# A mixture of experts regrouped by the number of their tokens: two on all tokens, four tiles of 128 slots, three of 64 slots in two column groups

### Which function is being tuned?

```python
def moe_swiglu(h, router_w, w1, w3, w2):
    ...
    logits = jnp.einsum('td,de->te', t, router_w).astype(jnp.float32)
    top_vals, top_idx = lax.top_k(logits, TOP_K)          # TOP_K = 2
    top_w = jax.nn.softmax(top_vals, axis=-1)
    gates = jnp.sum(jax.nn.one_hot(top_idx, N_EXPERTS, dtype=jnp.float32) * top_w[..., None], axis=1)
    ...
    for e in range(N_EXPERTS):                            # 8
        a = t @ w1[e]                                     # 256 x 1024 @ 1024 x 2816
        b = t @ w3[e]
        out = out + gates[:, e:e + 1] * ((jax.nn.silu(a) * b) @ w2[e])
```

### Which lines change?

The experts are ranked by the number of their tokens.

- The first two ("dense") work on all 256 tokens, without slots, in 2 x 11 steps like those of the dense network of layer 0. DVE multiplies their results by each token's gate and adds them (`add_dense`).
- Positions 2 to 5 are tiles of 128 slots ("broad"), like before, but with single banks for `up`, and with `down` one chunk behind `up` rather than two.
- Positions 6 and 7, and one more for an expert whose tokens don't fit (`POSITION`, `extra_i`), are tiles of 64 slots ("slim"). They take the pages as loaded, in plain f32, without `top` and `rest`. Two products run in the two halves of the columns of TensorE's array, one for each half of the output columns. Their 18 chunks lie between the dense steps (`SLIM_OF`: six steps of every seven).
- SyncE loads no expert's page before DVE has the ranking (`which_on`); it reads each expert's number at run time.
- ACT and DVE go ahead with splitting as far as six pages beyond the present one, as long as the places needed are free (`ahead`).
- `route` has fewer and wider operations; DVE makes `slot_of` for each job, two buffers in turn, where GpSimd did.
- Gathers multiply the whole f32 of `htok` by `slot_of`, two times 8 products of two records each, where four groups of eight fp32r products stood.

The new constants, SyncE's order of the first experts, the dense steps, the slim parts and the order on TensorE:

```diff
-OVER = 3
-TILES = EXPERTS + OVER
 CHUNKS = 6
 BLOCKS = (4, 4, 4, 4, 4, 2)
+DENSE = 2 * STEPS
+SLIM_OF = {7 * n + 2 + c: 6 * n + c for n in range(3) for c in range(CHUNKS)}
+SLIM_ENDS = (8, 15)
+BROAD = 4
+POSITION = (6, None, 7, 2, 3, 4, 5)
+JOBS = len(POSITION)
+            def experts():
+                sp.wait_ge(S["which_on"], 1)
+                dense = slim = broad = None
+                for p in range(DENSE):
+                    before = dense
+                    if p % STEPS == 0:
+                        dense = weights(number(which_i[0:1, p // STEPS:p // STEPS + 1]))
+                    f = 256 * (p % STEPS)
+                    for part in range(2):
+                        job, c = divmod(i, CHUNKS)
+                        if c == 0 and job == 1:
+                            sp.wait_ge(S["extra_on"], 1)
+                        if c == 0:
+                            s = POSITION[job]
+                            slim = weights(number(extra_i[0:1, 0:1] if s is None else which_i[0:1, s:s + 1]))
+                        up_pages(("s", i), c, slim)
+                        if c:
+                            down_pages(("s", i - 1), c - 1, slim)
+                    if p in SLIM_ENDS:
+                        down_pages(("s", CHUNKS * (p // 7) - 1), CHUNKS - 1, slim)
+                    if p:
+                        dense_down(p - 1, dense if p % STEPS else before)
+                for j in range(BROAD):
+                def up_dense(p):
+                    if p:
+                        pe.wait_ge(S["m_hid"], UP["d", p - 1] + 1)
+                    else:
+                        pe.wait_ge(S["hT_parted"], part_of_h(3))
+                    for part in range(2):
+                        w = both(expert_page("d", p, part), 256)
+                        for c in range(2):
+                            for k in range(KD):
+                                mm = three(two(psG[:, 0, part, T * c:T * c + T]), [v[:, k, P * c:P * c + P] for v in w],
+                                           [v[:, :, k, :] for v in (x_top, hT_rest)], k == 0, k == KD - 1)
+                        mm.then_inc(used, 1)
+                        if part == 0:
+                            within_dense(p)
+
+                def down_dense(p):
...
+                def down_dense(p):
+                    w = both(expert_page("d", p, 2), D)
+                    pe.wait_ge(S["m_part"], SPLIT_UP["d", p] + 1)
+                    if p == STEPS:
+                        pe.wait_ge(S["m_dadd"], 4)
+                    for h in range(TH):
+                        for q in range(2):
+                            for k in range(2):
+                                mm = three(psX[:, 2 * h + q, :], [v[:, p % 2, k, P * h:P * h + P] for v in d_parts],
+                                           [v[:, k, W * q:W * q + W] for v in w], p % STEPS == 0 and k == 0,
+                                           p % STEPS == STEPS - 1 and k == 1)
...
+                def up_slim(i):
+                    job, c = divmod(i, CHUNKS)
+                    n = slim_width(i)
+                    to = bank(2, "m_hid", UP["s", i] + 1)
+                    per = 4 if BLOCKS[c] == 4 else KD
                     for part in range(2):
                         for g in range(KD // per):
...
+                            w = whole(expert_page("s", i, part) + g, 2 * n)
                             for kk in range(per):
                                 k = per * g + kk
...
+                                for q in range(2):
+                                    mm = pe.matmul(to[64 * q:64 * q + 64, T * part:T * part + n], g_slim[:, k, 64 * q:64 * q + 64],
+                                                   w[:, kk, n * q:n * q + n], start=k == 0, stop=k == KD - 1)
+                            mm.then_inc(used, 1)
...
+                def down_slim(i):
+                    job, c = divmod(i, CHUNKS)
+                    pe.wait_ge(S["m_top"], UP["s", i] + 1)
+                    if c == 0 and job:
+                        pe.wait_ge(S["m_ypart"], job)
+                    for g in range(BLOCKS[c] // 2):
+                        w = whole(expert_page("s", i, 2) + g, D)
+                        for kk in range(2):
+                            f = 2 * g + kk
+                            q, b = divmod(f, slim_width(i) // P)
+                            for half in range(2):
+                                mm = pe.matmul(slim_out[64 * half:64 * half + 64, :], e_hidT[:, b, 64 * q:64 * q + 64],
+                                               w[:, kk, W * half:W * half + W], start=c == 0 and f == 0,
+                                               stop=c == CHUNKS - 1 and f == BLOCKS[c] - 1)
+                        mm.then_inc(used, 1)
...
+                def within_dense(p):
+
+                    if p in (0, 8, 15):
+                        gather(p // 7, 0, 2)
+                    if p == 1:
+                        turn_back(0, 2)
+                    if 9 <= p < 13 or 16 <= p < 20:
+                        scatter(p // 16, (p - 9) % 7, 2)
+                    if p >= 20:
+                        gather(3, p - 20, 2)
+
+                def within_tile(j, c):
+                    if c in (2, 3):
+                        scatter(2 + j, 2 * c - 3, 3)
+                    if c in (4, 5) and j + 1 < BROAD:
+                        gather(4 + j, c - 4, 3)
+
+                for p in range(DENSE):
+                    i = SLIM_OF.get(p)
+                    up_dense(p)
+                    if p in (0, 8, 15):
+                        gather(p // 7, 1, 2)
+                    if i is not None:
+                        up_slim(i)
+                        if i % CHUNKS:
+                            down_slim(i - 1)
+                    if p in SLIM_ENDS:
+                        down_slim(CHUNKS * (p // 7) - 1)
+                    if p:
+                        down_dense(p - 1)
+                    if i is not None:
+                        turn_slim(i)
+                    if p in SLIM_ENDS:
+                        turn_back(p // 7, 2)
+                hold[3] = ("m_ypart", 3)
+                for j in range(BROAD):
+                    for c in range(CHUNKS):
+                        up_tile(j, c)
+                        if c in (1, 2):
+                            scatter(2 + j, 2 * c - 2, 3)
+                        if c == 3:
+                            turn_back(3 + j, 3)
+                        if (j, c) == (0, 0):
+                            down_slim(3 * CHUNKS - 1)
+                            down_dense(DENSE - 1)
+                        elif c:
+                            down_tile(j, c - 1)
+                        else:
+                            down_tile(j - 1, CHUNKS - 1)
+                        turn_tile(j, c)
+                down_tile(BROAD - 1, CHUNKS - 1)
+                hold[0] = hold[1] = ("m_hid", UP["t", BROAD - 1, CHUNKS - 1] + 1)
                 for n in range(4):
-                    scatter(TILES - 1, n)
+                    scatter(JOBS - 1, n, n)
 
             def bank_free(l, i):
```

The ranking on DVE, and how far ACT and DVE go ahead in splitting:

```diff
+                step(dve.scalar_tensor_tensor(out=load_of, in0=psX[:, 2, 0:EXPERTS], scalar=8.0, in1=numbers, op0=ALU.mult, op1=ALU.add))
+                step(dve.max(out=sorted_of, in_=load_of))
+                step(dve.max_index(out=which_i[:], in_max=sorted_of, in_values=load_of), "which_on")
...
+                def ahead(n):
+
+                    while state[0] < min(n + TOP_SLOTS - 1, n0 + EXPERT_PAGES) and max(PG.top_free[state[0]], PG.free[state[0]]) < n:
```

More of the change, by code:

```diff
@@ L140, in __init__ @@
     def __init__(self):
-        self.slot, self.land, self.free, self.top, self.top_free, self.part = [], [], [], [], [], []
+        self.slot, self.land, self.free, self.top, self.top_free, self.part, self.split = [], [], [], [], [], [], []
         self.first = {}
@@ L146, in __init__, with phase @@
         self.parts = 0
-    def phase(self, name, count, split=True, slots=NP, tops=tuple(range(TOPS))):
+    def phase(self, name, count, split=True, slots=NP, tops=tuple(range(TOPS)), whole=()):
         n0 = len(self.slot)
@@ L153, in phase @@
         top_places = sorted(tops, key=lambda u: self.top_emptied[u])
+        turn = 0
         for k in range(count):
-            p, u = places[k % slots], top_places[k % len(tops)]
+            p, u = places[k % slots], top_places[turn % len(tops)]
+            parted = split and k not in whole
             self.landings[p] += 16
@@ L174, in pages_of_program @@
         else:
-            PG.phase("experts", TILES * PAGES_FFN, slots=SLOTS, tops=range(TOP_SLOTS))
+            PG.phase("experts", EXPERT_PAGES, slots=SLOTS, tops=range(TOP_SLOTS), whole=WHOLE)
     for l in range(2):
@@ new lines, in number, with up_pages @@
+            def number(at):
+                return sp.value_load(at, min_val=0, max_val=EXPERTS - 1)
+            def up_pages(key, c, w):
+                for part in range(2):
```

(34 more changed lines are left out.)

777 lines of the change are left out of this document (426 added, 351 removed).

### Where does the old version spend its time?

The page is one execution under the profiler, slowest core; times in us unless marked ns, Lnnn a source line. Parts: engine busy times, 40 slices in busy tenths (PEclk is TensorE's granted clock), DMA queues, the critical chain, the costliest instruction groups (busy, mean ns, idle before and its releaser), DMA issues.

```text
span 2741.3 us, 39811 instructions
## 1 busy us (share of the span) xinstructions
PE 2643.4 (96%) x16922; PEld 2345.2 (86%) x16922; DVE 1987.0 (72%) x1889; ACT 1609.6 (59%) x1501; POOL 36.6 (1%) x42
## 2 busy tenths in 40 slices
PE   6999999999998999999999999999799999899998
PEld 6999899898997888888888888888678898788997
DVE  5766654557667988888888898898654867556766
ACT  4554443354554777777777777777545555546454
POOL 0000000000002100000000000000000000000000
PEclk8999999999998999999999999999999999999999
DMA  7544455555445999999999999999555324455232
GB/s 195 183 155 153 153 173 185 175 175 179 154 147 187 374 343 345 362 347 345 357 354 342 345 365 341 350 365 341 197 171 167 110 98 152 161 177 176 82 119 97
DMA packets 335680, 630.22 MB, mean 230 GB/s; under 512 B 28624, under 2 KB 101648, under 8 KB 335504
## 3 DMA queue, kind: packets, MB, share of 16 engines
q1 hardware_dynamic: 334528, 625.58, 66.6%
q10 hardware_dynamic: 976, 2.10, 0.2%
HBM read 626.59 MB, written 1.05 MB: 229 GB/s over the span
## 4 chain that ended last, share of the span: by engine, by line
PE 92%; DVE 3%; ACT 2%; SPq 1%; issue 1%; DMA 0%; DVEq 0%; ACTq 0%
PE psG L619 65%; PE psX L619 16%; PE psG L1153 2%; PE psX L863 1%; PE psX L1084 1%; SPq L458 1%; DVE ring_rest L1948 1%; PE psX L898 1%; PE psG L1130 1%; PE psX L731 1%; ACT tops L1283 1%; PE psX L1114 0%; PE psX L753 0%; PE psX L608 0%; PE psX L1035 0%
## 5 line engine op out<-in xcount | busy, mean ns | idle before, releaser
L1948 DVE TENSOR_TENSOR ring_rest<-ring,tops 128x2048 fp32r<-128x2048 f32 (+1 forms) x303 | 690.3, 2288 | 292.2 <-ACT tops L1283 288.7
L1283 ACT ACTIVATE tops<-ring 128x2048 fp32r<-128x2048 f32 (+1 forms) x303 | 576.0, 1910 | 223.1 <-PE psG L619 203.3
L619 PE MATMUL psG<-hT_top,ring_rest 128*128 128x256 f32 x1632 | 467.3, 286 | 0.0
L619 PE MATMUL psG<-hT_top,tops 128*128 128x256 f32 x1376 | 401.0, 291 | 18.2 <-DVE ring_rest L1948 11.6
L619 PE MATMUL psG<-hT_rest,tops 128*128 128x256 f32 x1376 | 394.3, 287 | 0.0
L1948 DVE TENSOR_TENSOR ring_rest<-ring,tops_more 128x2048 fp32r<-128x2048 f32 x143 | 326.6, 2290 | 36.8 <-ACT tops_more L1283 34.2
L619 PEld LDWEIGHTS psG<-hT_top,ring_rest 128*128 128x128 f32 x1632 | 318.6, 195 | 0.0
L1283 ACT ACTIVATE tops_more<-ring 128x2048 fp32r<-128x2048 f32 x143 | 272.7, 1915 | 55.3 <-PE psG L619 38.3
L619 PEld LDWEIGHTS psG<-hT_top,tops 128*128 128x128 f32 x1376 | 268.6, 195 | 24.0 <-ACT arena L1283 11.1
L619 PEld LDWEIGHTS psG<-hT_rest,tops 128*128 128x128 f32 x1376 | 268.9, 195 | 0.3
L1283 ACT ACTIVATE arena<-psG 128x512 f32<-128x512 f32 (+2 forms) x144 | 95.9, 666 | 263.1 <-PE psG L619 174.9
(11 more groups left out here) (426 smaller groups left out, 5305.0 us busy)
## 6 DMA issues: line engine op xcount, KB each, us to landing
ring<-in_expert_w_dram SPq DMA_DIRECT2D x219, 1024.0 KB, 5.4
arena<-in_expert_w_dram SPq DMA_DIRECT2D x144, 1024.0 KB, 5.3
ring<-in_w_in_dram SPq DMA_DIRECT2D x136, 1024.0 KB, 5.2
ring<-in_dense_w_dram SPq DMA_DIRECT2D x33, 1024.0 KB, 5.2
ring<-in_w_out_dram SPq DMA_DIRECT2D x16, 1024.0 KB, 5.1
ring<-in_w_up_dram SPq DMA_DIRECT2D x12, 1024.0 KB, 5.0
ring<-in_w_proj_conv_dram SPq DMA_DIRECT2D x8, 1024.0 KB, 5.0
ring<-in_w_proj_hgrn_dram SPq DMA_DIRECT2D x8, 1024.0 KB, 5.1
```

The costliest lines, as they stand in the source:

```text
L619: mm = pe.matmul(dst, left[a], right[c], start=start and n == 0, stop=stop and n == 2)
L1283: act.activation(dst, src, func, **kw).then_inc(S[name], 1)
L1948: dve.tensor_tensor(part_of_page(rest_of(p), cols), part_of_page(raw(p), cols), part_of_page(top_of(PG.top[n]).bitcast(F32), cols), ALU.su ...
```

### How fast was the old version?

| what | value |
|---|---|
| three executions | 2734.96, 2734.99, 2737.26 us, median 2734.99 |
| the profiled execution | 2743.05 us, its span 2741.3 us |
| TensorE busy | 2643.4 us, 96% |
| DVE, ACT busy | 1987.0 us (72%), 1609.6 us (59%) |
| read from memory | 626.59 MB, 229 GB/s over the span |
| mean granted clock of TensorE | 0.978 |

### What was expected?

TensorE was taken as the bound of the expert stage, loads just behind. 874 + 964.2 + 5.5 + 2.5 = 1846.2 against 1962.9 for its end, 116.7 us less: 2735.0 - 116.7 = 2618.3, rounded 2619; range 2608 to 2652.

### Faster or slower?

Change in run time: -3.9%.

The changed kernel takes 2627.26 us in the median of four runs (2626.48 to 2628.07), the kernel before 2734.97 beside it: a ratio of 0.9605, 95% interval 0.9588 to 0.9621. That is 107.7 us less, where 116 (2735 to 2619) were forecast. The range forecast, 2608 to 2652, holds it. Its profiled execution took 2628.07 us, the span is 2626.4.

The account below looks back on a forecast made before the run.

Parts of the forecast that it names:

- What bounds it: Expert stage: TensorE sets the pace, the loads a hair behind (97 of 98.9 us in a tile before the change).
- The case that the loads bind: Rival for the expert stage: loads take 895 us from 864, end at 1759, before 1846; chance 0.01.
- The overlap of the column groups: Slim tiles: the second column group is free, so three tiles take 169.1 us, 6.8 up and 3.4 down a step.
- no overlap: Rival for the slim tiles: groups run one after the other, 169.1 us on top, 2788 in all; chance 0.05.
- Dense steps, broad tiles: Dense: 22 steps of 11.51 + 5.47 us, 373.6 us; four broad tiles of 93.1 us, 372.4 us.
- Entering and leaving column groups: Slim parts: 18 entered and left at 0.17 us of TensorE idle each, 6.1 us.
- Scatters: Scattering results: two products of 0.23 us, four a job, six jobs before the last, 11 us.
- Gathers: Gathering tokens in f32: 3.4 us a job, seven jobs, 24 us.
- Joints: Places between stage parts where TensorE might stall, not priced one by one: 2.5 us in all.
- The head: Stage start: ranking at about 863, page landing 5 us after issue, first product at 874; 5.5 us lost by the second step.
- Late pages and gates: Rival: splits and loads come late, up to about 2650 to 2655 us, middle at 2640; chance 0.15.
- The start of the sum: Stage times from the before-kernel's profiled execution, 8 us above the median; 116.7 us less taken from the 2735.0 median.

Follow-up runs that it names:

- e3: Changed kernel with only one narrow pair of products (64 moving columns) left for each slim page, all loads kept; 2580.11 us.
- e8: Changed kernel with the expert pages in a ring of 7 places instead of 10; 2642.93 us.
- e2: Changed kernel without the second column group's products in the slim tiles, loads kept; 2625.63 us.
- e5: Changed kernel with both products of each slim pair sent to the first column group; 2797.59 us.
- e1: Changed kernel with, for each slim page, all products of one column group, then all of the other, instead of turns; 2653.28 us.
- e6: Changed kernel with all 16 first products of a slim chunk for one column group, then all 16 for the other; 2727.34 us.
- e9: Changed kernel with slim first products in blocks of two products (four records) for each column group by turns; 2626.67 us.

### Why the prediction came out as it did

The forecast (2619, from a sum of 2618.3) is 8 us below the measured 2627; its range holds it. The mechanism was right, the sizes were mostly right, and these were off:

- **What bounds it.** Right. TensorE is busy without a gap in both long stretches. The loads as the next limit were not what e3 met: the limit 47 us below is the place of the splits, for which the forecast had no term. The case that the loads bind (1759 for the end of the stage, 87 us ahead of TensorE) was not reached by any run; e8 shows only that they need more than seven places. I had put a DMA share near 1 only in the groups of four slim steps; it is 0.93 there (from 1129 to 1201), and 0.99 in the broad tiles. Nine pages at 2.94 us are 26.5 of the 27.9 us of such a step, where I had 27.4 of 27.8.
- **The overlap of the column groups.** Right: 7.06 and 3.43 us, with e2 (free) and e5 (170 us if they share a group; 169.1 was my price for no overlap, and 2797.6 stands where 2788 was named). The step from 128 to 512 columns changed nothing.
- **Dense steps, broad tiles.** 11.51 us as forecast; a broad tile with its job is 98.84 us, where my terms give 93.1 + 3.4 + 0.6 + 1.8 = 98.9.
- **Entering and leaving column groups.** Mis-sized: 36 x 0.17 = 6.1. The rows show 7.06 - 6.83 = 0.23 at each entry and 5.71 - 5.47 = 0.24 at each exit, 18 x 0.47 = 8.5. And three parts were not counted: the last second products of each slim job stand by themselves between full products (1081.80, 1269.04 and 1455.68), where they take 1.87 instead of 1.71 us and the full ones behind them 5.67 or 5.71 instead of 5.47, 1.1 us for the three. Together 9.6, which is 3.5 more.
- **Scatters.** Mis-sized: two products of 0.23 us each. The slim jobs' scatter multiplies 64 rows, half of the array. There the first record takes 0.43 instead of 0.23 and the products behind it 5.94 instead of 5.75: 0.4 us for each of 12, 4.6 in all. I had priced such a change at the column groups and overlooked it here.
- **Gathers.** 1.79 x 2 = 3.58 us a job instead of 3.4, 1.0 us for the six that follow the first.
- **Joints.** 2.5 forecast, 1.0 + 1.1 measured. These four terms are 3.5 + 4.6 + 1.0 - 0.4 = 8.7 us, where the stretch from the second step to the end (960.2) is 8.4 longer than forecast (951.8); small terms, such as 3.6 us for the slim transposes where I had 4, go the other way.
- **The head.** Counted from the end of the layer before: the ranking was to be known after 12 us and stood after 12.0 (858.26), the register read takes 1.0 us as put (858.28 to 859.24), the first page lands 6.5 us after its issue and not 5, the first product is at 23.9 and not 22.9. The pages behind it were forecast too slow: 3.43 us for pages in rows of 1 KB, worked out from a stretch in which TensorE's pace held the loads back; they land (883.34 - 865.73) / 6 = 2.94 us apart. So the second step stands at 41.95 and not 43.3. The clock was at 1.2 GHz for the first 3 us of products, where I had put 4 to 10; a wait for the split of a page (1.4 us) follows at the second step, so this cost nothing, as forecast. The sum of the head is 1.3 us better than forecast.
- **Late pages and gates** (0.15). Did not come: 1.0 us at one joint. My room of 0.7 us behind DVE's multiplication was enough.
- **The start of the sum.** I counted the stage from 851.08 of an execution that lay 8 us above its median. In the stage the forecast is off by 8.4 - 1.3 = 7.1 us; taken from the profiled execution (2743.05 - 116.7 = 2626.4) the sum came within 2 us of the 2628.07 measured, but 4.8 us of that is luck, code ahead of the stage that ran slower in that one execution.

### What carries over to other kernels?

Products of 64 output rows can go in pairs to two column groups at no price, but only if the order of the program brings both groups to the array within three to four records of each other; the same instructions in another order lost 100 of 108 us. Each step into and out of half of the array costs TensorE 0.2 us twice, so put such products in long stretches, and count scatters of 64 rows too. When work is taken from the engine that sets the pace, leave that work out and read what it then waits for: here 148 us less work gave 47 us, and the DMA share of 0.97 pointed at the loads where the waits led to the order of the splits.

### What did the runs show that I had not expected?

- Two column groups don't go through TensorE in one order: with blocks of 8 records a second product of one group started at 976.71, ahead of the other's first products at 976.92, which stand before it in the program. The reach comes out at three to four records: 0.74 to 0.80 us at 0.214 us a record, 0.32 to 0.36 at 0.107.
- A product over 64 of the array's rows, next to full ones, takes 0.43 us instead of 0.23, and the full ones behind it begin 0.2 us late.
- The first page of the experts, issued after a pause, landed 6.5 us after its issue (6.0 to 6.3 in e1, e2, e5, e6, e8 and e9); over all loads of the stage the median is 6.0, where the kernel before had 5.3. The six pages behind it landed 2.94 us apart, pages in rows of 1 KB among them (372 GB/s from 874 to 888).
- In e3 a page could lie in the ring for 5 us and more while TensorE waited for it, since ACT's copy of it stands behind a gate in ACT's order.
